# Order of loads in a hybrid decoder layer: first tiles of x, first attention values, output weights, residual blocks and cross weights

### Which function is being tuned?

```python
proj = xn @ w_in                                  # q 3 groups x 4 heads, k, v 4 heads, u 512
q = rope_partial(rms_norm(q, q_norm_g), cos, sin) * (HEAD_DIM ** -0.5)
k = rope_partial(rms_norm(k, k_norm_g), cos, sin)
for g, (window, dilation) in enumerate(((128, 1), (512, 4), (2048, 16))):
    a, m, l = dilated_branch(q[:, :, g], k, v, window, dilation)
...
attn = num / den                                  # three branches merged by their denominators
pooled = pool_mixer(u, pool_w, pool_scale)        # trailing means over 2/4/8/16 positions
h = x + concat(attn, pooled) @ w_out
h = h + memory_cross_attention(rms_norm(h), rms_norm(mem), w_cq, w_ckv, cq_norm_g, ck_norm_g, w_co)
h = h + (silu(g) * u) @ w_down                    # g, u = split(rms_norm(h) @ w_gate_up)
```

### What was edited?

The order model gets two DMA paths that share bandwidth. In stage 1 the first loads of x no longer wait for one another, later ones are cut in two and placed earlier, and the third weight chunk waits for x. The values of head 0 are loaded in two parts, tiles 0 to 27 from within stage 1 and the rest after it. In attention the values of head 1 wait for the masks, the output weights come twelve units later and wait for those values, and the residual and cross loads change places.

```diff
-        SEM, DMA_LAT, BW = 0.12, 2.2, 210e3
+        SEM, DMA_LAT, BW, SHARE = 0.12, 2.0, 240e3, {"pool": 90e3, "hw": 190e3}
...
-                bus = max(bus, free[e]) + o.nbytes / BW
-                o.end = bus + DMA_LAT
+                q, other = ("pool", "hw") if e == "pool" else ("hw", "pool")
+                t0 = max(bus[q], free[e] + (3.5 if e == "pool" else 0.0))
+                beside = max(0.0, bus[other] - t0)
+                if beside * SHARE[q] >= o.nbytes:
+                    bus[q] = t0 + o.nbytes / SHARE[q]
+                else:
+                    bus[q] = t0 + beside + (o.nbytes - beside * SHARE[q]) / BW
+                o.end = bus[q] + DMA_LAT
...
-        load_x(2, 1, r=[("x", 0)])
-        load_x(3, 1, r=[("x", 1)])
+        load_x(2, 1)
+        load_x(3, 1)
         load_w(1, 0, r=[("ws", 0)])
         load_w(1, 1, r=[("ws", 1)])
-        load_x(4, 4, r=[("x", 2)])
+        load_x(4, 2)
+        load_x(6, 2)
...
-                ("k", 4): [lambda: load_x(8, 4)], ("k", 6): [lambda: load_x(12, 4)], ("k", 9): [lambda: load_x(16, 4)],
-                ("k", 5): [lambda: load_w(3, 0)], ("k", 7): [lambda: load_w(3, 1)],
+                ("v", 1): [lambda: load_x(8, 2)], ("v", 3): [lambda: load_x(10, 2)], ("k", 6): [lambda: load_x(12, 4)], ("k", 9): [lambda: load_x(16, 4)],
+                ("k", 8): [lambda: load_w(3, 0, r=[("x", 11)]), lambda: load_w(3, 1, r=[("x", 11)])],
...
-                ("v", 24): [lambda: load_x(28, 4)]}
+                ("v", 24): [lambda: load_x(28, 4)], ("v", 29): [lambda: load_v(0, 0)]}
...
-        def load_v(h):
+        def load_v(h, part=None, r=()):
...
+            dep = {0: range(28), 1: range(28, 32), None: range(32)}[part]
+            allv = [("vd", T) for T in dep] + list(r)
...
+            elif part == 0:
+                DMA("sp", o16[:, 0:1, :], s16[:, 0:1, :], allv, [("v16a", i)] + old)
+                DMA("sp", o16[0:96, 1:2, :], s16[0:96, 1:2, :], allv, [("v16b", i)] + old)
+                DMA("sp", o4[:, 0:4, :], s4[:, 0:4, :], allv, [("v4a", i)] + old)
+                DMA("sp", o1[:, 0:13, :], s1[:, 0:13, :], allv, [("v1a", i)] + old)
+            else:
+                DMA("sp", o16[96:128, 1:2, :], s16[96:128, 1:2, :], allv + [("v16a", i), ("v16b", i)], [("v16", i)] + old)
+                DMA("sp", o4[:, 4:5, :], s4[:, 4:5, :], allv + [("v4a", i)], [("v4", i)] + old)
+                DMA("sp", o1[:, 13:17, :], s1[:, 13:17, :], allv + [("v1a", i)], [("v1", i)] + old)
...
-        load_v(0)
+        load_v(0, 1)
 
         def late_loads():
             WLOAD(view(142 * KB, 3072, BF16), mask_d[:, 2304:5376], [("mk1", i) for i in (1, 2, 3)] + [("~", k) for k in wkeys([4, 5])])
-            load_v(1)
+            load_v(1, r=[("mk1", 1)])
+
+        def wout_loads():
             for i in range(2):
-                WLOAD(wout[:, i * 4096:(i + 1) * 4096], w_out_d[:, i * 4096:(i + 1) * 4096], [("wout", i)] + [("~", k) for k in stage1_small])
+                WLOAD(wout[:, i * 4096:(i + 1) * 4096], w_out_d[:, i * 4096:(i + 1) * 4096], [("wout", i)] + over(stage1_small),
+                      r=[("v16", 1)])
...
                 if v == 1:
                     late_loads()
+                if v == 13:
+                    wout_loads()
                 if r4 == 3 and g == 0:
                     if h + 2 < 4:
                         load_v(h + 2)
-                    if h != 2:
-                        load_h(h)
                     if h == 1:
+                        load_h(0)
+                    if h == 2:
                         DMA("sp", memf, mem_d, (), ["memf"] + over(slabkeys(1)))
-                    if h == 2:
                         for i in range(2):
                             WLOAD(wckv[:, i * 4096:(i + 1) * 4096], w_ckv_d[:, i * 4096:(i + 1) * 4096],
                                   [("wckv", i)] + over(vkeys(0)))
+                        load_h(1)
                     if h == 3:
                         WLOAD(wcq, w_cq_d, ["wcq"] + over(slabkeys(3)))
+                        load_h(3)
                         WLOAD(wco, w_co_d, ["wco"] + over(slabkeys(3)))
```

More of the change, by code:

```diff
@@ L104, in order @@
     def order(self):
-        SEM, DMA_LAT, BW = 0.12, 2.2, 210e3
+        SEM, DMA_LAT, BW, SHARE = 0.12, 2.0, 240e3, {"pool": 90e3, "hw": 190e3}
         avail = {e: [] for e in self.ENGS}
         free = {e: 0.0 for e in self.ENGS}
-        bus = 0.0
+        bus = {"pool": 0.0, "hw": 0.0}
         placed = [False] * len(self.ops)
@@ L662, in build_program @@
                             lambda: WLOAD(mk1_0, mask_d[:, 1280:2304], [("mk1", 0)])],
-                ("v", 24): [lambda: load_x(28, 4)]}
+                ("v", 24): [lambda: load_x(28, 4)], ("v", 29): [lambda: load_v(0, 0)]}
+        VB = [164 * KB, 124 * KB]
+        wkeys = lambda cs: [("w", c, kc) for c in cs for kc in range(8)]
+        vb_old = [[("x", T) for T in range(20, 28)], wkeys([2, 3, 4])]
+        v16 = [view(VB[i], 4096, BF16) for i in range(2)]
+        v4 = [view(VB[i] + 8 * KB, 2560, BF16) for i in range(2)]
@@ new lines, in build_program @@
+        v1 = [view(VB[i] + 13 * KB, 17 * 128, BF16) for i in range(2)]
+        attnT = view(108 * KB, 4 * 2048, BF16)
+        mk1 = [mk1_0] + [view(142 * KB + i * 2 * KB, 1024, BF16) for i in range(3)]
+        Pt = [view(156 * KB + i * 2 * KB, 1024, BF16) for i in range(4)]
+        rdt = [view(154 * KB, 512, F32), view(Z + 16 * KB, 512, F32)]
+        wout = view(Z, 8192, BF16)
+        stage1_small = [("qs", i, j, h) for i in range(3) for j in range(2) for h in range(4)] + [("rt1", i) for i in range(2)] + [("rt2", i) for i in range(2)] + \
+                       [("vst", i) for i in range(4)] + [("ust", i) for i in range(3)]
@@ new lines, in load_v @@
+        def load_v(h, part=None, r=()):
+            i = h % 2
+            old = over(vb_old[i]) if h < 2 else []
+            vd = v_dram[h]
+            dep = {0: range(28), 1: range(28, 32), None: range(32)}[part]
+            allv = [("vd", T) for T in dep] + list(r)
+            o16 = v16[i].rearrange("p (a c) -> p a c", a=2)
+            s16 = vd.rearrange("(a p r) d -> p a (r d)", a=2, r=16)
+            o4, s4 = v4[i].rearrange("p (a c) -> p a c", a=5), vd[1536:4096].rearrange("(a p r) d -> p a (r d)", a=5, r=4)
+            o1, s1 = v1[i].rearrange("p (a c) -> p a c", a=17), vd[1920:4096].rearrange("(a p) d -> p a d", a=17)
+            if part is None:
+                DMA("sp", o16, s16, allv, [("v16", i)] + old)
+                DMA("sp", o4, s4, allv, [("v4", i)] + old)
+                DMA("sp", o1, s1, allv, [("v1", i)] + old)
+            elif part == 0:
[7 more added lines that the diff above has]
+                DMA("sp", o1[:, 13:17, :], s1[:, 13:17, :], allv + [("v1a", i)], [("v1", i)] + old)
```

### What did one profiled run look like?

How to read it: one execution, slowest core, us unless ns; L and a number is a source line. 1 busy time by engine, 2 the same in 40 slices (tenths; PEclk the granted TensorE clock), 3 DMA queues, 4 the chain that set the end, 5 groups by cost and what they waited for, 6 DMA issues and landing times.

```text
span 1012.3 us, 16727 instructions; the slowest of 8 cores (998.9 to 1012.3 us)
## 1 busy us (share of the span) xinstructions
PE 953.9 (94%) x5716; PEld 474.3 (47%) x5716; DVE 446.1 (44%) x970; ACT 386.1 (38%) x726; POOL 170.5 (17%) x253
## 2 busy tenths in 40 slices
PE   1789999999998799989999999999999999999998
PEld 1345545555556575434443444444444444444443
DVE  2437793666774457656787221122261212211111
ACT  2436656555558785436784111112110111111000
POOL 1214453333340002111220000010110000010000
PEclk9989999999999999999999999999999999999999
DMA  9876434020039779400220345448476255539471
GB/s 220 207 139 162 116 54 77 14 51 12 11 101 182 226 214 194 114 0 1 37 48 1 47 79 84 84 74 125 97 130 138 42 84 84 83 61 138 80 143 59
DMA packets 65587, 96.45 MB, mean 95 GB/s; under 512 B 27616, under 2 KB 38752, under 8 KB 63328
## 3 DMA queue, kind: packets, MB, share of 16 engines
q0 software_dynamic: 28496, 50.96, 32.5%
q1 hardware_dynamic: 19968, 40.09, 12.5%
q10 hardware_dynamic: 17040, 4.33, 2.0%
HBM read 133.74 MB, written 12.58 MB: 145 GB/s over the span
## 4 chain that ended last, share of the span: by engine, by line
PE 88%; DMA 4%; DVE 2%; ACT 2%; issue 2%; ACTq 1%; POOL 0%; SPq 0%; DVEq 0%; POOLq 0%
PE psall L306 86%; DMA arena<-v_scr 3%; ACT arena L317 2%; PE psall L309 2%; DMA arena<-xt 1%; DVE arena L335 1%; ACTq L352 1%; DVE arena L324 1%; DVE arena L339 0%; DVE arena L329 0%; POOL arena L324 0%; ACT L317 0%; DVE arena L346 0%; SPq L352 0%; DVEq L203 0%
## 5 line engine op out<-in xcount | busy, mean ns | idle before, releaser
L306 PE MATMUL psall<-arena 128*128 128x512 bf16 (+4 forms) x5396 | 943.1, 335 | 51.4 <-DMA arena<-xt 14.8
L306 PEld LDWEIGHTS psall<-arena 128*128 128x128 bf16 x5396 | 454.2, 100 | 517.9 <-issue 87.0
L317 ACT ACTIVATE arena<-psall 128x512 bf16<-128x512 f32 (+4 forms) x350 | 226.1, 670 | 321.6 <-PE psall L306 295.7
L324 POOL TENSOR_TENSOR arena<-arena 128x256 f32<-128x256 bf16 (+5 forms) x192 | 124.7, 661 | 334.4 <-DVE arena L335 160.1
L324 DVE TENSOR_TENSOR arena<-arena,psall 128x512 bf16<-128x512 f32 x88 | 60.5, 688 | 238.9 <-PE psall L306 235.0
L317 ACT ACTIVATE arena<-arena 128x512 f32<-128x512 f32 (+5 forms) x292 | 114.8, 410 | 125.0 <-DVE arena L324 67.2
L324 DVE TENSOR_TENSOR arena<-psall,arena 128x512 f32<-128x512 f32 (+1 forms) x128 | 86.4, 687 | 149.7 <-PE psall L306 144.9
L335 DVE SCALAR_TENSOR_TENSOR arena<-psall,arena 128x128 bf16<-128x128 f32 (+2 forms) x372 | 111.2, 357 | 58.4 <-ACT arena L317 29.4
L324 DVE TENSOR_TENSOR arena<-arena 128x1024 bf16<-128x1024 bf16 (+3 forms) x86 | 57.9, 676 | 42.2 <-ACT arena L317 31.0
L339 DVE TENSOR_REDUCE arena<-arena 128x4 f32<-128x512 bf16 x80 | 54.0, 681 | 48.6 <-ACT arena L317 48.5
L355 POOL DMA_DIRECT2D arena<-w_gu_t x22 | 16.5, 753 | 290.6 <-PE psall L306 290.6
(11 more groups left out here) (14 smaller groups left out, 15.7 us busy)
## 6 DMA issues: line engine op xcount, KB each, us to landing
arena<-w_gu_t POOLq DMA_DIRECT2D x22, 1024.0 KB, 8.6
arena<-w_in_t SPq DMA_DIRECT2D x12, 1024.0 KB, 7.9
arena<-w_d_t POOLq DMA_DIRECT2D x8, 1408.0 KB, 18.0
arena<-xr SPq DMA_DIRECT2D x4, 2048.0 KB, 13.0
outT<-arena SPq DMA_DIRECT2D x32, 256.0 KB, 4.0
arena<-xt POOLq DMA_DIRECT2D x7, 1024.0 KB, 12.1
v_scr<-arena ACTq DMA_DIRECT2D x32, 128.0 KB, 2.7
arena<-v_scr SPq DMA_DIRECT2D x4, 1024.0 KB, 8.0
```

The lines of the kernel that those rows point to most:

```text
L306: P.op("pe", lambda e: e.matmul(out, lhsT=lhsT, rhs=rhs, start=start, stop=stop), r, w, max(0.056, 0.003 + size(out) / 2400))
L317: P.op("act", lambda e: e.activation(out=out, in_=in_, func=func, **kw), r, w, 0.18 + 0.00085 * size(out))
L324: P.op(eng, lambda e: e.tensor_tensor(out=out, in0=in0, in1=in1, op=op), r, w, dcost(eng, size(out), per))
```

### How fast was the old version?

| | |
|---|---|
| time, median of 3 runs | 1014.95 us (1014.15 to 1016.04) |
| the profiled execution | 1013.88 us; span of the slowest core 1012.3 us, of the fastest 998.9 us |
| TensorE busy | 953.9 us of the span (94%) |
| VectorE, ScalarE, GpSimd busy | 446.1, 386.1 and 170.5 us |
| DMA | 96.45 MB, mean 95 GB/s |
| chain that ended last | PE 88%, DMA 4%, DVE 2%, ACT 2%, issue 2% |

### Faster or slower?

The kernel now needs 1.7% less time.

The changed kernel takes 997.78 us (995.97 to 999.2, four runs) beside 1014.55 us for the kernel before on the same chip: a ratio of 0.9832, 95% interval 0.9813 to 0.9852, or 16.8 us less. All comparisons here use only runs in which no die ran at a lowered clock: four of the changed kernel, two to five of each kernel made for the experiments, and for one of these no interval is given.

The account below looks back on a forecast made before the run. TensorE bounds the kernel and only its gaps can be won: 1015 - 2.5 (stage 1) - 6.5 (start of attention) = 1006 us, with nothing charged for later residual and cross loads; range 997 to 1015.

Parts of the forecast that it names:

- scaled weights and normalised keys rather than x: Stage 1: after x tile 0, whose 14.80 us wait stays, TensorE mostly lacks these, so earlier x tiles help little.
- the 2.5 us: Stage 1, near 56 us: share counted as won of TensorE's 4.12 us gap behind a store of values holding ScalarE.
- 11.6 us of idle TensorE: Start of attention: 9.0 us standing still between 303 and 336, plus 2.55 us without visible cause before 344.
- 6.5 of them as won: Start of attention: 6.5 of 11.6 us won by moving most head 0 values into stage 1, output weights later.
- a wait of 2.55 us without a visible cause: Start of attention, before 344 us: TensorE wait of 2.55 us, counted within the 11.6 us.
- cross weights that come too late: Cross weights pushed back 12.7 us, TensorE waiting about 11, rest winning 6: 1020 us; slower by over 0.2%, chance 0.11.
- the stretch that I feared: 390 to 413 us in the kernel before: DMA already full at 237 GB/s, while residual blocks and cross weights come later.

### Why was the prediction right in the direction and too small in the size?

I forecast 1006 us (997 to 1015) and 997.78 was measured, at the very edge of the range: 16.8 us were won where I had counted 9.0. The direction held, for the most part not for the reason I gave, and that the time still fell within the range is in good part luck: the largest cause stands in no term of my sum.

**The main cause is the new order model, not the new loads.** The kernel before with the new model alone, none of the new loads in it, takes 0.9845 of the time before (0.9821 to 0.9868); the whole change takes 0.9832 (0.9813 to 0.9852). All the new loads with the old model take 1.0144 (1.0124 to 1.0164). The model decides the order in which each engine takes its instructions, the issues of loads among them, and I passed it over: I read the diff as loads that move, and assumed the rest of the order stays. That is the step that failed.

**In stage 1, the projections, I said TensorE lacks scaled weights and normalised keys rather than x, and counted 2.5 us.** As a mean of the cores 7.7 us were won there (attention begins at 294.1 instead of 301.8 us). The observation was right and the conclusion wrong: I took what it lacked as given, though the change moves it. Before, VectorE's order put the statistics of x tile 0 ahead of the scaling of the first weight chunk, so it idled 7.86 us for tile 0 and scaled at 17.27 us what was scaled at 9.33 us in the changed kernel. Exchanging these two in the kernel before, with old model and old loads (1007.65 and 1009.83 us in two runs), brought attention forward by 4.7 us as a mean of the eight cores (301.8 to 297.0); the model alone brought it forward by 9.0 (to 292.7). The gain of that one place is not a fixed sum: under the new model, with the statistics put first again, only 1.2 us were lost as a mean of the cores, partly because TensorE then waits less for x (20.6 instead of 21.8 us).

The Trainium skill says in "Trainium Architecture — The Big Picture", section "Inside one NeuronCore", that each engine has its own instruction stream and the engines meet only at semaphores. The trace agrees: those 7.86 us of VectorE stand ahead of work that waited for nothing on TensorE.

**I counted the 2.5 us because a store of values, whose issue had held ScalarE and TensorE behind it, would find an emptier DMA.** That term failed outright. The store held ScalarE for 10.62 us instead of 8.57, and TensorE waited 5.77 behind it instead of 4.12. The third weight chunk, put behind the x tiles, and the next chunk start together at 40.67 us, and are in flight when that store comes. The timeline of SyncE's queue of the kernel after, and under it its DMA view, 48 to 60 us (packets, MB, share of 16 engines; then KB and us to landing):

```profile
40.67 3.00 SPq L358 DMA_DIRECT2D arena<-w_in_t  x4
...
q1 hardware_dynamic: 453, 3.33, 83.4%
q0 software_dynamic: 138, 0.25, 14.2%
q10 hardware_dynamic: 454, 0.11, 4.2%
...
v_scr<-arena ACTq DMA_DIRECT2D x1, 128.0 KB, 23.7
```

q1 carries SyncE's loads and q10 the stores: 3.33 MB of loads beside 0.11 MB of stores. So the new loads of stage 1 gave nothing that shows: on core 1, the waits for x fell from 22.3 us with the model alone to 15.3 with the whole change, and waits for VectorE's scalar-tensor operations rose there from 0.6 to 8.5. Adding them to the model made stage 1 longer by 2.0 us as a mean of the cores (292.7 to 294.7), adding them to model and attention loads by 0.9 (293.2 to 294.1). These means come from one execution of each kernel, and the times do not separate the pairs beyond their intervals.

**At the beginning of attention I counted 11.6 us of idle TensorE and 6.5 of them as won, because most of head 0's values would be loaded in stage 1 and the output weights behind head 1's values.** This mechanism exists. As a mean of the cores TensorE stood still for 6.5 us of the first 33 us of attention before and for 4.0 after, and here the loads did it and not the order: with the model alone it was 7.6 us, with the new loads of attention added to the model 4.0, and with all the new loads under the old model 3.7. With the new loads the values of head 1 came in time on every core, where five of eight had waited for them before and two still with the model alone. So the term is worth 2.5 to 3.7 us instead of 6.5. I had read it from core 1, where 8.8 of the first 33 us were idle, more than on the average core; there 5.0 were won.

From the beginning of attention to the end the time fell by 10.2 us as a mean of the cores (706.0 to 695.8), and the model alone makes 6.4 of it (699.6). It makes them later than I had looked: from 33 to 100 us after the beginning of attention the idle time fell from 6.3 to 3.7 us with the model alone, and from 100 to 266 us, in the stages behind attention, from 6.4 to 2.3. For ScalarE alone TensorE waited 6.6 us on every core before, and 1.7 to 4.0 us with the model alone.

The 11.6 us also held a wait of 2.55 us without a visible cause, and such waits did not shrink: as a mean of the cores they were 3.4 us before, 6.3 with the model alone and 4.5 with the whole change. By the traces TensorE was waiting for its next instructions there (the rows are at the end of this document).

**As a rival I had named cross weights that come too late, so that TensorE waits some 11 us for them. It did not occur.** In the kernel after, TensorE on no core waited for any load but x, and in the stretch that I feared, 379.8 to 402.8 us after the change, it is busy for 22.61 of 23.00 us with the DMA engines 0.96 full.

What stays open: which of the model's numbers makes the order behind the first 33 us of attention better, since only the 3.5 us for GpSimd's loads was taken out by itself (0.9849, as the model alone); and why all the new loads under the old model cost TensorE some 10 us of waiting for VectorE behind attention, on every core.

### What carries over to other kernels?

When a program derives the order of instructions from a cost model, a changed constant in that model is a change of the kernel, and the largest one here: price it first, by looking for an engine that idles while its next but one instruction could run. Loads and order belong together: the same loads came with a gain of 1.7% under the order made for them and a loss of 1.4% under the old one, though in the stretch they were made for they won about the same under both. Compare stretches that hold the same work, counted from a common event and not from the start of the span, and on all cores: one core can be far from the mean. A load moved out of one crowded stretch lands in another, so look at what is issued at that moment.

### What did the runs show of the hardware that I had not expected?

A store of 128 KB whose issue takes ScalarE 0.37 us elsewhere held it for 10.62 us when the other queues had 98% of the DMA engines' time (83.4 + 14.2), and two such stores for 16.12 us in the kernel with old order and new loads. ScalarE's next activation starts only after it (59.63 us, after 10.76 us of idle time). The Trainium skill says in "DMA: Bandwidth & Descriptors", section "Issuing engines are not separate DMA queues", that DMAs issued by different engines run on the same 16 DMA engines and interleave, which agrees with this trace. It also calls the time to initiate a DMA usually small relative to the DMA itself; here it was 10.62 of 23.7 us to landing, and the measurement decides.

TensorE also stood still for up to 10.67 us without a releaser among the semaphores, on one core of the kernel with the model alone, while attention's loads ran. The DMA view of the same core, 300 to 317 us and 317 to 318.2 us, shows the queue that the profile calls "instruction":

```profile
319.59 12.96 PE L312 MATMUL psall<-arena 128*128 128x128 bf16 x156 [10.67 <-issue]
```

```profile
q0 software_dynamic: 1076, 2.13, 73.3%
q1 hardware_dynamic: 2599, 1.04, 25.5%
q14 instruction: 1, 0.01, 0.1%
```

```profile
q0 software_dynamic: 60, 0.11, 51.1%
q8 instruction: 1, 0.02, 4.9%
```

For 17 us the loads of GpSimd and SyncE took 98.8% of the DMA engines' time, and no packet began on q8. Then one packet of 16 KB came on q8, at 317.14 us for 0.93 us, and TensorE went on 1.5 us after its end. This is no accident of one core: in the eight kernels TensorE has 128 such gaps over 0.8 us, all in attention, and each of them ended 0.8 to 1.7 us (median 1.4) after the end of a packet on q8, of which an execution has 48. A moment taken at random in that part of attention falls so behind a q8 packet in 9% of cases. So these waits are for TensorE's next instructions. Why a packet came late is not shown: that it did so while loads filled the DMA engines suggests that it stood behind them, and no run was made to test it.
